# Rounding the scaled tokens one gate tile later on ScalarE, and splitting the third weight tile of both down stages earlier

### What does this kernel compute?

```python
def adaln_in(x, g, shift, scale):
    return rmsnorm(x, g) * (1 + scale[:, None, :]) + shift[:, None, :]

def retention(h, w_in, w_out):
    proj = h @ w_in
    q, k, v, g = jnp.split(proj, [H * dk, 2 * H * dk, 2 * H * dk + H * dv], axis=-1)
    ...                                   # o: chunked retention of q, k, v, normalised by head
    return (jax.nn.silu(g) * o) @ w_out

def conv_ffn(h, w_up, conv_w, conv_b, w_down):
    u = h @ w_up                          # 2 x 2816 columns
    u_pad = jnp.pad(u, ((0, 0), (CONV_WIDTH - 1, 0), (0, 0)))
    uc = conv_b + sum(conv_w[j] * u_pad[:, j:j + S] for j in range(CONV_WIDTH))
    gate, val = jnp.split(uc, 2, axis=-1)
    return (jax.nn.silu(gate) * val) @ w_down
```

### What was edited?

In the gate stage ScalarE's rounding of a piece, which stood after the SiLU of the gate tile in which VectorE scales that piece, now stands in the next gate tile, behind the split of that tile's `feed` and ahead of its SiLU. In the first layer's up stage ScalarE's part of the split of the third down tile is taken ahead of the last `conv_silu`. In the second layer's, both ScalarE and VectorE take their part of it ahead of their last convolution steps. No work is added or removed.

```diff
             for f in range(4 * RH):
                 feed(N_G + f + 2)
+                for step, k in TOKEN_STEPS[f - 1] if f > 0 else ():
+                    if step == "scale":
+                        tokens_hi(k)
                 act.wait_ge(w_done, N_G + f + 1)
...
                     act.dma_start(ktab, ktab_d).then_inc(ktab_in, 16)
-                for step, k in TOKEN_STEPS[f]:
-                    if step == "scale":
-                        tokens_hi(k)
+            for step, k in TOKEN_STEPS[4 * RH - 1]:
+                if step == "scale":
+                    tokens_hi(k)
...
                         if val == 0 and f > 0:
                             gated_ffn_hi(0, f - 1, W)
+                    if f == FT - 1:
+                        feed(N_DOWN0 + 2)
                     conv_silu(0, f, W)
                 gated_ffn_hi(0, FT - 1, W)
 
             def up_own():
                 for i in range(2 * FT + 1):
+                    if i == 2 * FT:
+                        feed(N_DOWN1 + 2)
                     if i < 2 * FT:
                         feed(N_UP1 + i + 2)
...
             def ffn(end, n_up, n_down):
                 for i in range(2 * FT + 1):
-                    if i < 2 * FT:
+                    if i < 2 * FT or end == 3:
                         feed(n_up + i + 2)
```

### Where does the old version spend its time?

One profiled execution on the slowest core, in us unless ns is written; L12 is line 12 of the kernel. 1 busy time (PEld: TensorE's weight loads), 2 busy tenths in 40 slices (PEclk: granted clock), 3 DMA queues, 4 the chain that ended last, 5 costly groups with the idle time before them and its releaser, 6 DMA issues.

```text
span 963.0 us, 16659 instructions; the slowest of 8 cores (951.0 to 963.0 us)
## 1 busy us (share of the span) xinstructions
PE 883.7 (92%) x6546; PEld 820.0 (85%) x6546; DVE 720.5 (75%) x1201; ACT 460.7 (48%) x864; POOL 132.0 (14%) x130
## 2 busy tenths in 40 slices
PE   4489989999999989999889999999999999999896
PEld 2378878888899889999869999999978677999895
DVE  2974565887768767887767888888579847999764
ACT  2354441221412223333546666644446666999762
POOL 0000000000000000000034444310030002455300
PEclk9599999999999999999989999999979999999899
DMA  8996563335088877776925777689716114777760
GB/s 240 346 292 145 189 198 99 123 139 174 20 261 288 259 247 227 260 262 165 322 77 190 218 244 225 234 251 331 238 35 208 56 35 142 224 266 262 246 226 23
DMA packets 58775, 192.38 MB, mean 200 GB/s; under 512 B 6086, under 2 KB 13640, under 8 KB 58441
## 3 DMA queue, kind: packets, MB, share of 16 engines
q1 hardware_dynamic: 49712, 177.67, 57.0%
q10 hardware_dynamic: 8985, 13.64, 5.3%
HBM read 187.56 MB, written 3.73 MB: 199 GB/s over the span
## 4 chain that ended last, share of the span: by engine, by line
PE 49%; DVE 26%; DMA 12%; issue 6%; ACT 5%; POOL 1%; SPq 1%; ACTq 0%; DVEq 0%
PE ps L460 13%; PE ps L462 12%; PE ps L461 12%; DVE w_split L1361 10%; DMA raw<-in_stream 8%; DVE raw L1344 3%; ACT w_split L981 3%; PE ps L466 2%; PE ps L467 2%; DMA x_keys<-in_x 2%; DMA raw_first<-in_stream 2%; PE ps L713 1%; DVE conv L1787 1%; PE ps L719 1%; PE ps L529 1%
## 5 line engine op out<-in xcount | busy, mean ns | idle before, releaser
L1361 DVE TENSOR_TENSOR w_split<-raw,w_split 128x1024 fp32r<-128x1024 f32 x224 | 275.3, 1233 | 84.0 <-ACT w_split L981 79.6
L981 ACT ACTIVATE w_split<-raw 128x1024 fp32r<-128x1024 f32 x224 | 234.6, 1053 | 141.5 <-DMA raw<-in_stream 86.3
L460 PE MATMUL ps<-tokens,w_split 128*128 128x260 f32 (+1 forms) x448 | 147.2, 329 | 19.5 <-DVE tokens L1419 11.4
L462 PE MATMUL ps<-tokens,w_split 128*128 128x260 f32 (+1 forms) x448 | 144.0, 321 | 0.0
L461 PE MATMUL ps<-tokens,w_split 128*128 128x260 f32 (+1 forms) x448 | 143.6, 320 | 0.0
L1344 DVE SCALAR_TENSOR_TENSOR raw<-raw,c_row 128x1024 f32<-128x1024 f32 x96 | 119.4, 1251 | 23.0 <-DMA raw<-in_stream 22.5
L460 PE MATMUL ps<-h_layer,w_split 128*128 128x260 f32 x384 | 110.2, 287 | 5.2 <-POOL h_layer L1947 5.2
L460 PEld LDWEIGHTS ps<-tokens,w_split 128*128 128x128 f32 x448 | 87.2, 195 | 29.3 <-issue 10.5
L462 PE MATMUL ps<-h_layer,w_split 128*128 128x260 f32 x384 | 109.3, 285 | 0.0
L461 PE MATMUL ps<-h_layer,w_split 128*128 128x260 f32 x384 | 109.3, 285 | 0.0
L1910 POOL TENSOR_TENSOR small<-small 65x4 f32<-65x4 f32 (+2 forms) x13 | 13.0, 1001 | 683.8 <-DVE small L1383 349.0
(11 more groups left out here) (219 smaller groups left out, 2033.0 us busy)
## 6 DMA issues: line engine op xcount, KB each, us to landing
raw<-in_stream SPq DMA_DIRECT2D x312, 512.0 KB, 5.0
raw_first<-in_stream SPq DMA_DIRECT2D x16, 512.0 KB, 16.5
raw<-in_xt SPq DMA_DIRECT2D x8, 512.0 KB, 5.4
x_keys<-in_x ACTq DMA_DIRECT2D x2, 1528.0 KB, 16.7
gs_dram<-spare ACTq DMA_DIRECT2D x16, 130.0 KB, 3.7
silu_g<-gs_dram ACTq DMA_DIRECT2D x1, 2080.0 KB, 11.0
x_keys<-in_x SPq DMA_DIRECT2D x1, 1040.0 KB, 13.5
qtab<-in_qtab ACTq DMA_DIRECT2D x1, 1040.0 KB, 11.1
```

The costliest lines, as they stand in the source:

```text
L460: pe.matmul(o, wh, xh, start=first, stop=False)
L462: return pe.matmul(o, wl, xh, start=False, stop=last)
L981: act.activation(w_r[:, m % NW, 0, :], landed(act, PLACE[m]), ACT.Copy).then_inc(w_hi, 1)
L1361: v.tensor_tensor(w_r[:, m % NW, 1, :], landed(v, PLACE[m]), w_r[:, m % NW, 0, :].bitcast(F32), ALU.subtract).then_inc(raw_used, 1)
```

### What were the times without the change?

| | us |
|---|---|
| median of 2 runs | 964.33 (960.69 to 967.97) |
| profiled execution, its own time | 965.02 |
| profiled execution, span of its slowest core (core 1) | 963.0 (eight cores: 951.0 to 963.0) |

### Did it help?

The edit saved 1.1% of the run time.

| | before | changed |
|---|---|---|
| median, us | 965.87 (17 runs) | 954.63 (18 runs) |
| profiled execution: span of the slowest core, us | 963.0 | 955.9 |
| the same, mean of the eight cores, us | 956.6 | 945.9 |

The ratio of the runs is 0.9887, 95% interval 0.9861 to 0.9913: 10.9 us less (8.4 to 13.4). The kernel is faster, by less than 2%. The medians are of all runs; the ratio leaves out the slow ones, 1006.2 us before and 989.3 us changed.

What follows compares the result with a forecast made beforehand. TensorE was taken to set the pace where the change acts, except in waits for split tiles. Gains of 6 + 1.1 + 1 = 8 us off 964.3, less about 1 us taken back, gave 957.0 us, range 951.5 to 961.5.

Steps and rivals of the forecast that it cites:

- The gate stage's waits would go: Gate stage: nearly all of TensorE's five waits for split tiles, 6.1 us in all, go; 5.5 to 6 us gained.
- VectorE would keep up at 2.6 us a tile: Gate stage: VectorE's 1.23 us split and some 1.35 us token work a tile stay under TensorE's roughly 2.85 us.
- all 1.1 us should go: First layer's down stage: TensorE's 1.1 us wait for the third tile goes, as ScalarE's split fits into a gap.
- The second layer's, 1 us: Second layer's down stage: of TensorE's 2.7 us wait about 1 us is gained, as VectorE's split delays the last taps.
- About 1 us given back to DMA: Later, DMA-fed stages may take back about 1 us of the 8 us saved.
- The way to 966 us: Strongest opposing case: gate saving becomes DMA waits, second layer's delayed taps cost more than its early split gives; ends at 966.

### Why was the prediction right, and which of its terms were not?

**The main cause.** The kernel became faster by 10.9 us (ratio 0.9887, 0.9861 to 0.9913) chiefly because ScalarE and VectorE no longer take turns in the gate stage. Before, ScalarE rounded a piece of tokens only after VectorE had scaled it, VectorE scaled it only after its own split of a weight tile, and that waited for ScalarE's split, which stood behind the rounding of the piece before. TensorE waited 6.1 us for split tiles in that stage. With the rounding moved one tile later and nothing else changed, the kernel took 7.1 us less (4.9 to 9.1), with no wait of TensorE for a split tile in that stage. With the rounding left in place and VectorE's scaling put ahead of its split instead, it took 7.0 us less. Two different cuts of one loop, one result: the loop was the cause.

**The gate stage's waits would go: right; their worth, 5.5 to 6 us: too small for the stage.** The stage, from its first to its last SiLU, fell from 55.1 to 45.8 us on the mean of eight cores, 9.3 us. The term was sized by the sum of TensorE's waits, 6.1 us, and not by the loop that the prediction had itself found. That loop delivered three split tiles in 11.2 us where TensorE needs 8.6. Over the twelve tiles this makes an estimate of 10.4 us, less what the tiles split ahead cover. TensorE's waits are less than that, since it also took longer over its products. Its granted clock fell to 0.50 of full speed for some 3 us, behind the first, the second or the third of its three long waits (1.9 us each up to the fall), as the core may be. But this did not make the stage longer: four cores waited 6.1 us and four 4.8 us, and the stretch was 55.1 us on all eight. What half clock cost shows where it fell last: those four cores reached the next stage 54.9 us after the first SiLU, the others after 53.3 us, 1.6 us sooner, and the changed kernel after 45.5 us. The Trainium skill, "TensorE: Matmul & The Clock Gate", Part 1, "What's actually happening", has two states for the clock behind the gate, half and full. In this stage of core 1 the trace agrees: windows of 1 us show 0.50 or 1.00, and 0.54 and 0.76 only where the clock falls or rises. It does not agree everywhere: in a kernel like the one before, but with thirty weight loads behind the key stage cut to an eighth, core 4 stood at a third value from 140 to 252 us:

```profile
140.00:252.00 112.00, 111.84 (x504) 0.81 0.47 135
```

**VectorE would keep up at 2.6 us a tile: right.** TensorE was busy 46.0 of 46 us in the stage afterwards, and VectorE idled only 6.7 us for ScalarE's splits between 94 and 146 us, where it had idled 17.2. TensorE did not wait for a split tile once.

**The first layer's down stage, "all 1.1 us should go": right at the third tile, not for the stage.** TensorE's wait there is gone, and the stretch is 1.2 us shorter. But over the whole stage its waits for split tiles fell from 1.2 to 0.5 us only, as shorter ones came later. When thirty weight loads of an earlier stage were cut to an eighth in both kernels, the stretch was 68.3 us in both. So the size of this gain is not shown.

**The second layer's, 1 us: the wait was right, the worth of the stage too small.** As forecast, splitting the third tile early delays the last taps, so that the 2.7 us wait becomes 0.9 us for the last gated piece and 0.7 us for the next tile, 1.1 us less. The stretch became 2.5 us shorter on the mean of eight cores (46.7 to 44.2), and 3.2 us on the slowest. Here TensorE sets the pace behind the wait, and the clock is the rest: before, it fell to 0.50 behind the 2.7 us wait on six of eight cores (47.3 to 47.5 us), and not on the other two (44.7 us, with the same wait); after the change the stretch was 44.2 us on all. When TensorE was given idle products to do in that wait, with nothing else changed, the clock stayed at 1.00 and the stretch was 44.9 us in place of 47.4 on the slowest core. How much of the 2.5 us is the early split's is less sure: with the gate stage's reordering alone and the old down stage, the slow stretch came on four cores only and was shorter (46.0 to 46.3 us), and the mean was 45.4 us. From there the early split took 1.2 us.

**What the down stages add to the whole is not shown.** With their two reorderings alone the ratio was 1.0007 (0.9976 to 1.0038). With idle products in TensorE's 2.7 us wait it was 1.0026 (1.0000 to 1.0053). Yet the second layer's stretch was 2.3 and 1.8 us shorter in their traces. The gate stage's reordering alone (7.1 us less) and that of the down stages alone (0.7 us more) add up to 6.4 us; with their intervals this can just be reconciled with the 10.9 us of the whole change. Some 4.5 us of it appear in no kernel that had only one part. The metric is the slowest of eight cores, and the stage of the weighted tokens alone differs by up to 10 us from core to core, so 2 or 3 us are hard to see in it.

**About 1 us given back to DMA: not shown.** The slowest core's trace seemed to say 5 us: its lead shrank from 10.5 us at the end of the gate stage to some 5.5 us in the middle of the program. In the stage of the weighted tokens, through which the weights stream by DMA, the mean of eight cores says 1.0 us longer (106.6 to 107.6), with a range of 103.2 to 112.9 among the changed kernel's cores. Two kernels with the old gate stage, and so with no lead to lose, took just as long in it: 108.0 us with idle products added in the second down stage, 108.8 us with the down stages alone reordered. With thirty of that stage's weight loads cut to an eighth it took 99.4 us in the order of before and 99.5 after, on nearly every core alike. So these loads cost some 7 us and scatter the cores, and the slowest core's 5 us are within that scatter. The way to 966 us that the prediction named, the lead turned into DMA waits and the late taps dearer than the early split's gain, did not come.

**The sum.** 6 + 1.1 + 1 - 1 off 964.3 us gave 957 us; 954.6 was measured. The forecast held since the gate stage's term was the large one and its mechanism was read rightly. Part of the agreement is luck: in the traces the gate stage gained 9.3 us in place of 6 and the second down stage 2.5 in place of 1, while some 2 us of the gate stage's gain and all of the down stages' did not show at the end of the kernels that had only one part.

### What carries over to other kernels?

When two engines each wait for the other once in every round, add up the round and set it against what the third engine needs: here 11.2 us for three tiles against 8.6 us of TensorE. Price the loop by that difference and not by the waits of the third engine, which are less when that engine itself runs slower. Taking one step out of the loop lets the two overlap, whichever engine's order is changed. Price a pause by where the engine sets the pace behind it: half clock behind a wait cost nothing in the length of the gate stage, which the loop set, and 2.7 us in the second down stage. Before a gain or a loss is read from the slowest core's trace, lay the same stretch of all cores side by side, and of kernels without the change too.

### What was not expected of the hardware?

The granted clock fell to 0.50 right behind waits of TensorE of 1.9 and 2.7 us, with 13 products in 2.5 us instead of some 24. It did not fall behind every one. Of the gate stage's three long waits, 11.2 us apart, it fell behind the first on one core, behind the second on three and behind the third on four, once on each. The 2.7 us wait was followed by a slow stretch on six of eight cores of one execution and by none on two, with a cost of 2.7 us or 0 on the stretch; where the timing ahead of it had shifted, four cores paid 1.3 to 1.6 us and four nothing.
